# Unread transposes and three squares on VectorE in the head, the last pair's sums at unit 8 of the down stage, and relaxed waits of the queue

**Profile.** How to read it: one execution, slowest core, us unless ns; L and a number is a source line. 1 busy time by engine, 2 the same in 40 slices (tenths; PEclk the granted TensorE clock), 3 DMA queues, 4 the chain that set the end, 5 groups by cost and what they waited for, 6 DMA issues and landing times.

```text
span 1157.1 us, 15784 instructions
## 1 busy us (share of the span) xinstructions
PE 1120.7 (97%) x5120; PEld 896.1 (77%) x5120; DVE 822.5 (71%) x1164; ACT 558.3 (48%) x992; POOL 465.3 (40%) x405
## 2 busy tenths in 40 slices
PE   7999999999999989999999999999989999999996
PEld 6788766665888867888888888888778888888885
DVE  6694876673468799878787878787756756757565
ACT  5412577775224455545444454445354545534232
POOL 0176542322566046765676566754400201201000
PEclk9999999999999999999999999999999999999999
DMA  6511000104662126444544454345885665534341
GB/s 206 207 38 44 1 12 12 38 18 154 207 204 102 55 73 210 163 136 154 172 163 136 158 169 173 131 168 191 307 308 189 194 196 188 182 94 131 91 141 74
DMA packets 138432, 161.61 MB, mean 140 GB/s; under 512 B 8755, under 2 KB 105354, under 8 KB 133770
## 3 DMA queue, kind: packets, MB, share of 16 engines
q1 hardware_dynamic: 138080, 160.82, 41.6%
q10 hardware_dynamic: 298, 0.11, 0.0%
HBM read 115.55 MB, written 45.35 MB: 139 GB/s over the span
## 4 chain that ended last, share of the span: by engine, by line
PE 83%; DVE 8%; DMA 2%; issue 2%; ACT 2%; POOL 2%; SPq 0%; DVEq 0%; POOLq 0%; ACTq 0%
PE ps L297 25%; PE ps L299 25%; PE ps L298 25%; PE ps L855 2%; PE ps L836 2%; DVE WL L2028 1%; DMA t_scratch<-XT 1%; PE ps L706 1%; DMA TL<-s_scratch 1%; ACT SF L1169 1%; PE ps L847 1%; DVE SF L2127 1%; DMA SF<-in_x_prompt 1%; DVE WDHL L1885 1%; PE ps L667 1%
## 5 line engine op out<-in xcount | busy, mean ns | idle before, releaser
L297 PE MATMUL ps<-XH,WH 128*128 128x512 f32 x722 | 288.1, 399 | 1.4 <-DVE WL L2028 0.8
L299 PE MATMUL ps<-XH,WL 128*128 128x512 f32 x722 | 281.7, 390 | 0.0
L298 PE MATMUL ps<-XL,WH 128*128 128x512 f32 x722 | 281.6, 390 | 0.0
L297 PEld LDWEIGHTS ps<-XH,WH 128*128 128x128 f32 x722 | 136.0, 188 | 33.7 <-issue 4.8
L297 PE MATMUL ps<-GHL,WH 128*128 128x512 f32 x394 | 154.7, 393 | 6.5 <-DVE GHL L2228 5.0
L298 PEld LDWEIGHTS ps<-XL,WH 128*128 128x128 f32 x722 | 136.1, 188 | 29.0 <-issue 2.2
L299 PEld LDWEIGHTS ps<-XH,WL 128*128 128x128 f32 x722 | 135.8, 188 | 28.6
L298 PE MATMUL ps<-GHL,WH 128*128 128x512 f32 x394 | 153.9, 391 | 0.0
L299 PE MATMUL ps<-GHL,WL 128*128 128x512 f32 x394 | 153.9, 391 | 0.0
L333 ACT ACTIVATE WH<-WR 128x1024 fp32r<-128x1024 f32 (+3 forms) x45 | 45.5, 1011 | 138.7 <-PE ps L299 124.5
L2224 DVE TENSOR_TENSOR WL<-WR,WH 128x512 fp32r<-128x512 f32 x77 | 59.1, 768 | 66.9 <-ACT WH L1571 66.7
(11 more groups left out here) (237 smaller groups left out, 2250.2 us busy)
## 6 DMA issues: line engine op xcount, KB each, us to landing
TL<-in_w_up SPq DMA_DIRECT2D x48, 256.0 KB, 3.5
s_scratch<-XT SPq DMA_DIRECT2D x11, 1024.0 KB, 4.7
XT<-in_w_down SPq DMA_DIRECT2D x11, 1024.0 KB, 6.5
t_scratch<-XT SPq DMA_DIRECT2D x11, 1024.0 KB, 3.8
WR<-t_scratch SPq DMA_DIRECT2D x44, 256.0 KB, 2.7
TL<-s_scratch SPq DMA_DIRECT2D x44, 256.0 KB, 3.0
WR<-in_w_up SPq DMA_DIRECT2D x40, 256.0 KB, 3.2
WR<-in_w_down SPq DMA_DIRECT2D x33, 256.0 KB, 3.5
```

The costliest lines, as they stand in the source:

```text
L297: pe.matmul(out, wh, xh, start=first, stop=False, skip_group_check=skip)
L298: pe.matmul(out, wh, xl, start=False, stop=False, skip_group_check=skip)
L299: return pe.matmul(out, wl, xh, start=False, stop=last, skip_group_check=skip)
```

**Old kernel.**

| what | before |
|---|---|
| median of three runs | 1158.01 us (1157.69 to 1158.6) |
| the profiled execution's own time | 1158.92 us |
| its span | 1157.1 us |
| TensorE matmul busy | 1120.7 us, 97% |
| VectorE busy | 822.5 us, 71% |
| ScalarE busy | 558.3 us, 48% |
| GpSimd busy | 465.3 us, 40% |
| mean DMA rate | 140 GB/s |

**Task.**

```python
h = _rmsnorm(x, norm1) @ w_in              # head: sums of squares of x, and the first product
...                                        # latent attention and pooling
x = x + concat([attn, pool]) @ w_out
up = _dwconv3(_rmsnorm(x, norm2) @ w_up, conv_w, conv_b)
gate, val = up[..., :D_FF], up[..., D_FF:] # D_FF = 2816: 22 blocks of 128, 11 pairs
x = x + (silu(gate) * val) @ w_down
g = sigmoid(_rmsnorm(x, norm3) @ w_ple_gate + b_ple_gate)
x = x + (p @ w_ple_proj) * g
return _rmsnorm(x, final_norm)
```

**Patch.** Four things change. TensorE makes 8 transposes of the identity before the first unit of x and 18 before the fifth, which write a bank that nothing reads. Three of the eight sums of squares move from ScalarE to VectorE, and one `spread` goes three k-tiles earlier. In the entry of the up stage two products of VectorE go behind two weight splits and a sum. In the down stage GpSimd starts the last pair's sums only after the low part of g of eight units; the queue's wait for all sums at unit 11 becomes one for all but the last pair's, the last pair's stores move from units 6 and 9 to 12 and 14, and the loads of x2 move from units 11 and 14 to 16 and 17, each behind one wait.

```diff
@@ sync
-            sp.wait_ge(x_sq, 2 * TT)
+            sp.wait_ge(x_sq, ACT_SQUARES)          # ACT_SQUARES = 5
...
                 if n == NPAIR:
+                    sp.wait_ge(t_out, 16 * last)
+                    sp.wait_ge(s_out, 16 * last)
+                if n == 16:
                     sp.wait_ge(t_out, 16 * NPAIR)
+                    load_x2(1)
+                if n == 17:
                     sp.wait_ge(s_out, 16 * NPAIR)
+                    load_x2(0)
...
-                if n == 6:
+                if n == 12:
                     store_s(last)
-                if n == 9:
+                if n == 14:
                     store_t(last)
...
-                if n in (NPAIR, NPAIR + 3):
-                    load_x2(1 if n == NPAIR else 0)
@@ tensor
-            for u in range(5):
+            def unread(count):
+                for _ in range(count):
+                    pe.transpose(ps[0][:, 0:P], ident[:, :], ident[:, :])
+
+            unread(8)
+            for u in range(4):
                 x_unit(u)
+            unread(18)
+            x_unit(4)
...
-                        in_tile(a, s, range(6 if s else 2))
+                        in_tile(a, s, range(3 if s else 2))
                         spread(B_X + 1 - s, 5 - s)
-                        in_tile(a, s, range(6 if s else 2, KT))
+                        in_tile(a, s, range(3 if s else 2, KT))
@@ scalar
-            squares(0)
-            squares(1)
+            squares(range(ACT_SQUARES))
@@ vector
-            dve.wait_ge(x_sq, 2 * TT)
+            for row in range(ACT_SQUARES, NSEQ * TT):
+                s, t = divmod(row, TT)
+                dve.wait_ge(x_in[row], 16)
+                ...
+                dve.tensor_tensor_reduce(R[:, :, :].rearrange("p s t -> p (s t)"), xtok[s][:, t, :], xtok[s][:, t, :], 1.0, 0.0,
+                                         ALU.mult, ALU.add, col[:, SSX + row:SSX + row + 1]).then_inc(x_split, 1)
+            dve.wait_ge(x_split, NSEQ * KT + NSEQ * TT - ACT_SQUARES)
+            dve.wait_ge(x_sq, ACT_SQUARES)
...
                 if behind:
                     up_lo(quarter(f, 1), UP_SLOT["3"], i * 14 + (base + 6))
-                    product(0, 1, 1)
-                    product(0, 1, 0)
                 up_lo(quarter(f, 3), UP_SLOT["4"], i * 14 + (base + 7))
                 if more:
                     up_lo(quarter(1 - f, 1), UP_SLOT["2"], i * 14 + (base + 8))
                 add_c22(i, f)
+                if behind:
+                    product(0, 1, 1)
+                    product(0, 1, 0)
@@ gpsimd
             t_sums(NPAIR - 2)
+            pool.wait_ge(g_lo, 8)
             s_early(NPAIR - 1)
```

More of the change, by code:

```diff
@@ L71 @@
 ACT_TURNED = (1, 3, 5, 7, 9)
+ACT_SQUARES = 5
 BANK = {"1": 0, "2": 0, "6": 1, "7": 1, "4": 1, "5": 2, "3": 2}
@@ L1054, in _ @@
             pe.wait_ge(sq_sum, 2 * KT - 1)
-            pe.wait_ge(x_sq, 2 * TT + 1)
+            pe.wait_ge(x_sq, ACT_SQUARES + 1)
             for t in range(TT):
@@ L1161, in x_unit, with squares @@
                 act.activation(XH[:, s, f, :], x_bank(u)[:, :], ACT.Copy, scale=par[:, N1 + f:N1 + f + 1]).then_inc(x_hi, 1)
-            def squares(s):
-                for t in range(TT):
+            def squares(rows):
+                for row in rows:
+                    s, t = divmod(row, TT)
                     act.wait_ge(x_in[s * TT + t], 16)
-                    if s + t:
-                        act.wait_ge(x_sq, s * TT + t)
+                    if row:
+                        act.wait_ge(x_sq, row)
                     act.activation(SF[:, 4096:5120], xtok[s][:, t, :], ACT.Square,
@@ L1744, in diagonal @@
                 ins.then_inc(diag_ready, 1)
-            dve.wait_ge(x_sq, 2 * TT)
+            for row in range(ACT_SQUARES, NSEQ * TT):
+                s, t = divmod(row, TT)
+                dve.wait_ge(x_in[row], 16)
+                if row > ACT_SQUARES:
+                    dve.wait_ge(x_split, NSEQ * KT + row - ACT_SQUARES)
+                dve.tensor_tensor_reduce(R[:, :, :].rearrange("p s t -> p (s t)"), xtok[s][:, t, :], xtok[s][:, t, :], 1.0, 0.0,
+                                         ALU.mult, ALU.add, col[:, SSX + row:SSX + row + 1]).then_inc(x_split, 1)
+            dve.wait_ge(x_split, NSEQ * KT + NSEQ * TT - ACT_SQUARES)
+            dve.wait_ge(x_sq, ACT_SQUARES)
             mean(col[:, V_COL:V_COL + 8], col[:, SSX:SSX + 8], D, v_ready)
```

**Forecast.** TensorE was taken to bound the kernel, 1120.7 of 1157.1 us busy. Head 2.3, entry of the up stage 1.7 and down stage 6 sum to 10 us, so 1148 us, range 1144 to 1153.

**Effect.** New time over old: 0.9901, so faster.

| what | before | after |
|---|---|---|
| median of four runs each | 1158.3 us (1157.69 to 1158.83) | 1145.8 us (1144.82 to 1148.04) |
| ratio, 95% interval | | 0.9901 (0.9885 to 0.9917) |
| profiled execution's own time | 1158.92 us | 1144.88 us |
| its span | 1157.1 us | 1143.1 us |

The changed kernel is 12.5 us faster in the medians; by the interval of the ratio, 9.6 to 13.3 us.

What follows compares the result with a forecast made beforehand.

Steps and rivals of the forecast that it cites:

- Down stage: Down stage: relaxed waits, spread stores and x2 loads remove nearly all of 5.0 us waits and about 2 of slow matmuls; 6 us.
- Head: Head: unread transposes bring the fast clock some 4 us earlier (3 us), giving back 0.5 to 1; diagonal ready; 2.3 us.
- Entry of the up stage: Up stage's entry: TensorE's 4.4 us of waits for weight splits behind two products, now put later, partly come back; 1.7 us.
- feared starving of units 16 to 18: Down stage: queue held at units 12, 14, 16, then two 1 MB transfers, starves them; about 1162 us; slower: 3%.

**Why the prediction came near, and where its terms were off.**

The largest single cause of the 12.5 us is one place in the transfer queue: 3.9 us by the medians, 5.4 of 14.0 between the two traces. The head follows with 3.3 by the medians, so near that the intervals overlap. Before, the loads of down unit 11 stood behind the landing of the last pair's sums of w_down (t), whose store took 9.25 us, and those of unit 12 behind the first x2 load too; unit 12's tile of s took 8.66 us where 3.0 is the median. TensorE stood still for 3.55 us and then ran matmuls 0.43 us apart instead of 0.23 until 853 us. With that wait relaxed to the earlier pairs and the x2 loads put behind units 16 and 17, and nothing else changed, the kernel took 1153.64 us beside 1157.53, and the stretch from 384 us (the last `spread` before the up stage) to 1035 us (the first behind the down stage) became 5.4 us shorter in the trace. The x2 loads had to move with the wait, since they overwrite the buffer that the store reads; so what the wait and what the x2 load ahead of unit 12 would each have cost alone is not shown. The rest of the 12.5 us comes from the head, from later sums of GpSimd and, in small, from the entry of the up stage.

**Down stage: 6 us forecast, 6.0 by the medians, 7.7 between the two traces.** The step was that relaxed waits remove the 5.0 us of waits and 2 us of slow matmuls, while GpSimd's sums slow VectorE without harm. The first half held for the long stall and the slow matmuls behind it. But the 5.0 us had two causes that the forecast took for one. Only 3.55 us were the queue's; three waits of 0.4 us came from VectorE, whose two-tensor subtractions took 1.78 us instead of 0.69 beside GpSimd's sums (what made a last one of 0.2 us is open). With the queue's edits alone these three waits stayed; without GpSimd's wait the changed kernel took 1147.77 us, 2.0 more, though the intervals overlap, and they were back. With the sums put later, VectorE is slowed just as much (1.78 us again, from 819 us on), but by then it has its lead, and TensorE does not wait for it. So placing the sums was not a risk that had to be paid for, as the forecast had it, but a further 1.8 us in the trace. All down edits together, with nothing else, took 1151.59 us beside 1157.6, and 7.4 us off that stretch.

VectorE's slowing bears out the Trainium skill, page "SBUF — State Buffer", section "SBUF: two separate sides". It says that a VectorE instruction with two SBUF inputs and a GpSimd instruction that reads SBUF take the shared pair of ports one at a time, each for a whole instruction. This case agrees: beside GpSimd's sums of 1.62 us VectorE's subtractions took 1.78 us and started 1.70 us apart.

**Head: 2.3 us forecast, 4.1 in the profile, 3.3 by the medians of the head alone.** The step was 3 us from the earlier fast clock, 0.5 to 1 given back by transposes that run past the arrival of x, and a diagonal that is ready. Two sizes were off. The squares with the earlier spread were counted only as what keeps the diagonal ready, and they won 1.6 us by themselves between 17 us and the head's end, by the starts of the same matmuls (1156.7 us beside 1157.6, not to be told from no change), the transposes 1.7 by themselves, and both 3.3 in the trace (1154.26 us beside 1157.53); in each of the four traces that have them, the squares won 1.6. And in the changed kernel's trace the transposes gave nothing back (the fifth unit started at 10.65 us, before at 10.60), but in two of the other three traces that have them the unit followed them without a wait at 11.85 us (the head alone) and 12.00 (the whole change but GpSimd's wait), later than in any trace without them (10.46 to 11.45). These two were 3.3 and 3.1 us ahead of the kernel before at the head's end, and 1.7 and 1.5 by 70 us, since the clock fell behind the 16 one-column matmuls there; so 4.1 is the best of three traces, and in part luck.

What the transposes buy is less than sure. The third matmul of the first product, in the eight traces:

| kernel | start us | length us |
|---|---|---|
| unread transposes: whole change | 12.43 | 0.40 |
| transposes alone | 13.28 | 0.40 |
| both head parts | 13.27 | 0.40 |
| whole change without GpSimd's wait | 13.43 | 0.40 |
| none: before | 13.20 | 0.63 |
| squares alone | 13.58 | 0.63 |
| queue edits alone | 14.05 | 0.63 |
| down edits alone | 12.41 | 0.40 |

With them TensorE was fast in four of four traces, without them in one of four. The transposes alone could not be told from no change over ten runs (ratio 0.9989, 0.9974 to 1.0004). The Trainium skill, page "TensorE: Matmul & The Clock Gate", section "Part 1: The HAM clock gate (the "warmup" mystery)", says that the moment of the rise varies from run to run of one kernel. The four traces without transposes, whose heads have the same instructions on TensorE up to there, agree: the product's first matmul of 0.40 us or less starts at 12.18, 16.17, 16.97 and 17.42 us. The page gives 0.5 us either way; these lie 5 us apart, and the measurement decides.

**Entry of the up stage: 1.7 us forecast, 0.6 measured.** The step was that 4.4 us of waits for weight splits stand behind two products, and that putting these later frees part of them. This step failed: the four waits lie at 420, 424, 428 and 431 us, ahead of the products, which VectorE made at 438 us:

```profile
438.13 3.48 DVE L2142 TENSOR_TENSOR SF<-SF 128x512 f32<-128x512 f32 x2
```

Of the 4.4 us 3.0 stayed, and the other 1.4 were no gain: they are gone as well in four of the five kernels without this edit that were run (3.0 to 3.1 us), since TensorE ran at the slow level from 414 to 418 us there (after the change) and came later to the next two. The wait that the edit removed was another, for a sum of VectorE. The timeline of TensorE before has it:

```profile
444.58 0.50 PE L297 MATMUL ps<-CHL,WH 128*128 128x512 f32 x1 [1.17 <-DVE ps L2117]
```

and after it is gone, but the next block pays part of it:

```profile
451.81 0.50 PE L298 MATMUL ps<-WDHL,WH 128*128 128x512 f32 x1 [0.57 <-DVE ps L2132]
```

By the starts of the same matmuls, the lead went from 5.8 to 7.2 us at the first of these places and fell to 6.4 behind the second. VectorE was the limit there: work put later on a full engine meets TensorE again. No run had this edit alone, but the other kernel that has it also won 0.6 us from 430 to 470 us, and the five without it won nothing there.

**The sum.** 10 us were forecast and 12.5 measured. By the trace, 4.1 (head), 0.6 (entry) and 7.7 (down) make 12.4, and 1.6 more in the two profiled executions is a slow stretch at 378 us that the one had and the other had not. By the medians, the head alone (3.3) and the down part alone (6.0) make 9.3, and 9.9 with the entry's 0.6. That this is the 10 of the forecast is in part luck, since the entry was 1.1 us too high and the head 1.0 too low. The missing 2.6 us lie within the intervals of the ratios; 0.7 of them is that the kernel before took 1158.3 us beside the changed one and 1157.6 beside the others, and what the rest is stays open. The feared starving of units 16 to 18 came only in small: with the down edits alone TensorE waited 0.6 us at unit 17 for the low part of g, and in the changed kernel its matmuls lost 0.4 us there (849.5 us) and hardly anything else from 815 to 880 us.

**What to carry to other kernels.**

A wait in a queue that runs in program order holds all that stands behind it, also loads that do not need what it waits for: ask of each which pair or tile the next loads read, and wait for that one alone. What stands in the queue between the wait and the load that comes late counts too, here a transfer of 1 MB. A total of waits by one releaser can hide two causes; their single lengths (3.55 and three of 0.4 us) told them apart. When the clock of TensorE can fall behind a wait or not, from run to run, one profile overstates or hides 1.6 us at each such place, and an edit worth less needs many runs.

**What the runs showed of the hardware.**

The level of TensorE's clock changed at other places in each trace of nearly the same instructions. At 378.5 us, behind sixteen matmuls of one column, the granted clock was 0.53 before, and behind the same matmuls it was 1.00 after (374.3 us). At 55 to 61 us it was 0.72 with the transposes alone and 1.00 in the kernel before. From 846 to 853 us, at the queue's stall, it was 0.77 before, and with the transposes alone 0.56. A fall during a stretch where TensorE waited anyway, as after the change at 415 us, cost nothing in the end: the lead lost there (1.6 us) was back within two waits for VectorE.
